# Seven wide products without a use, placed between the output projection and the up projection of a hybrid decoder layer

## The diff under test

TensorE's program gets seven products whose result nobody reads: `ones_r` as weights, the first 512 columns of `mgT_h` moving, into `fb[0]`. Four stand ahead of `residual_turn(1)`, three behind it and ahead of the up projection. They carry no wait and no semaphore.

```diff
+            def keep_warm(n):
+
+                for _ in range(n):
+                    pe.matmul(fb[0][:, :], ones_r[:, :], mgT_h[:, :, :].rearrange("p k t -> p (k t)")[:, 0:GRP], start=True, stop=True)
+
+            keep_warm(4)
             residual_turn(1)
+            keep_warm(3)
             for kf in range(KF):
                 up_tile(kf)
                 if kf == 2:
```

## The program it belongs to

```python
D_MODEL, SEQ, D_FF, FFN_CONV = 1024, 512, 2816, 3

def hybrid_mixer(...):
    ...
    return (ga * ya + gb * yb + gcg * yc) @ w_o

def conv_glu_ffn(xn, w_up, conv_ffn, w_down):
    h = causal_dwconv(xn @ w_up, conv_ffn)
    gate, up = jnp.split(h, 2, axis=-1)
    return (jax.nn.silu(gate) * up) @ w_down

def reference(x, ...):
    h = x
    for l in range(DEPTH):
        h = h + hybrid_mixer(rmsnorm(h, norm1_g[l]), ...)
        h = h + conv_glu_ffn(rmsnorm(h, norm2_g[l]), w_up[l], conv_ffn[l], w_down[l])
    return rmsnorm(h, norm_f)
```

## Where the time went without the edit

| | us |
|---|---|
| median of 3 runs | 502.45 |
| lowest and highest run | 501.64, 532.04 |
| profiled execution, its own time | 501.92 |
| its span, slowest core (4) | 500.0 |
| shortest span of its cores (2) | 427.7 |
| TensorE busy, core 4 | 467.4 (93%) |
| VectorE busy, core 4 | 289.0 (58%) |

### One profiled run, no edit

How to read it: one execution, slowest core, us unless ns; L and a number is a source line. 1 busy time by engine, 2 the same in 40 slices (tenths; PEclk the granted TensorE clock), 3 DMA queues, 4 the chain that set the end, 5 groups by cost and what they waited for, 6 DMA issues and landing times.

```text
span 500.0 us, 6224 instructions; the slowest of 8 cores (427.7 to 500.0 us)
## 1 busy us (share of the span) xinstructions
PE 467.4 (93%) x2254; PEld 389.7 (78%) x2254; DVE 289.0 (58%) x619; ACT 179.7 (36%) x368; POOL 136.6 (27%) x122
## 2 busy tenths in 40 slices
PE   6889997899999989988799999999999999999993
PEld 2657885788888867866688545899999999999851
DVE  3876999745665677769665557313222212343795
ACT  4515443226253655756467225100000000111671
POOL 3500121575335657985576000000000000000000
PEclk9799999999999989999899999755555555555798
DMA  7974220125221654568457599943455444455630
GB/s 226 302 278 153 86 84 14 71 84 173 82 85 41 222 180 149 193 212 271 168 165 227 172 296 360 320 149 131 159 168 169 155 129 147 159 169 168 197 140 21
DMA packets 13095, 83.41 MB, mean 167 GB/s; under 512 B 1542, under 2 KB 1798, under 8 KB 3594
## 3 DMA queue, kind: packets, MB, share of 16 engines
q1 hardware_dynamic: 13066, 83.02, 50.6%
HBM read 82.76 MB, written 0.26 MB: 166 GB/s over the span
## 4 chain that ended last, share of the span: by engine, by line
PE 72%; DVE 17%; POOL 5%; issue 2%; ACT 2%; DMA 2%; SPq 0%; DVEq 0%; ACTq 0%; POOLq 0%
PE acc L884 30%; PE acc L512 4%; PE acc L488 3%; DVE w_l L1292 3%; PE acc L458 3%; PE acc L490 3%; PE acc L489 3%; PE acc L460 3%; PE acc L459 3%; PE gb L904 3%; POOL w_l L1174 2%; PE gb L905 2%; DVE cy L1343 2%; PE gb L658 2%; DMA x_in<-xT_in 2%
## 5 line engine op out<-in xcount | busy, mean ns | idle before, releaser
L884 PE MATMUL acc<-r,ring 128*128 128x66 f32 x704 | 148.5, 417 | 0.0
L884 PEld LDWEIGHTS acc<-r,ring 128*128 128x128 f32 x704 | 148.3, 329 | 0.0
L920 ACT CAST w_h<-ring 128x512 fp32r<-128x512 f32 x188 | 110.0, 619 | 88.1 <-PE acc L490 42.0
L1292 DVE TENSOR_TENSOR w_l<-ring,w_h 128x512 fp32r<-128x512 f32 x94 | 80.5, 860 | 36.1 <-ACT w_h L920 35.8
L1174 POOL TENSOR_TENSOR w_l<-ring,w_h 128x512 fp32r<-128x512 f32 x54 | 76.2, 1415 | 53.2 <-ACT w_h L920 52.9
L1707 DVE TENSOR_TENSOR u_sb<-acc,rf_row 128x264 f32<-128x264 f32 x11 | 4.8, 433 | 100.1 <-PE acc L884 84.0
L488 PE MATMUL acc<-w_h,xw_h 128*128 128x512 f32 x96 | 44.4, 463 | 8.1 <-DVE w_l L1292 6.2
L458 PE MATMUL acc<-xg_h,w_h 128*128 128x512 f32 x112 | 46.7, 417 | 2.1 <-DVE w_l L1292 2.1
L1154 ACT ACTIVATE yth<-yc 128x128 f32<-128x128 f32 x11 | 3.4, 309 | 123.6 <-DVE yc L1716 123.6
L460 PE MATMUL acc<-xg_h,w_l 128*128 128x512 f32 x112 | 43.8, 391 | 0.0
L459 PE MATMUL acc<-xg_l,w_h 128*128 128x512 f32 x112 | 43.7, 390 | 0.0
(11 more groups left out here) (288 smaller groups left out, 662.7 us busy)
## 6 DMA issues: line engine op xcount, KB each, us to landing
ring<-wstream_in SPq DMA_DIRECT2D x74, 1024.0 KB, 5.4
x_in<-xT_in SPq DMA_DIRECT2D x4, 512.0 KB, 9.0
ring<-wstream_in SPq DMA_DIRECT2D x2, 512.0 KB, 9.9
msk<-masks_in SPq DMA_DIRECT2D x1, 832.0 KB, 7.7
xres<-xres_in SPq DMA_DIRECT2D x1, 264.0 KB
gf<-gf_in SPq DMA_DIRECT2D x1, 264.0 KB
amask<-amask_in SPq DMA_DIRECT2D x1, 256.0 KB, 21.6
out<-res SPq DMA_DIRECT2D x2, 128.0 KB, 2.5
```

Source lines behind the costliest of these rows:

```text
L884: mm = pe.matmul(acc[a % 2][:, c:c + ROWS], w[:, at_w:at_w + P], r32[:, k, :], start=k == 0, stop=k == KT - 1)
L920: act.copy(w_h[place(p)][:, piece_half(hf)], piece_raw(p, hf)).then_inc(sig["hi_ok"], 1)
L1292: dve.tensor_tensor(w_l[place(p)][:, c], piece_raw(p, 0), w_h[place(p)][:, c].bitcast(F32), ALU.subtract)\
```

## Forecast, written ahead of the run

Three cores at half rate in the up projection bound the kernel. With all at full rate: 430.9 for the slowest, plus 0.7 for the products, 1.9 outside the span and 0.1 for the median, 433.6 us; range 430 to 442.

## Timing with the edit

Faster: a run takes 13.5% less time than it did.

| us | before | with the seven products |
|---|---|---|
| median | 502.07 | 434.78 |
| executions | 501.64, 501.69, 502.45, 532.04 | 433.22, 434.11, 435.46, 462.47 |
| profiled execution, its own time | 501.92 | 433.22 |
| its span, slowest core | 500.0 (core 4) | 431.4 (core 5) |

The ratio is 0.865, 95% interval 0.861 to 0.869. One more execution of the change, 434.80, stands outside this table.

The account below looks back on a forecast made before the run.

Parts of the forecast that it names:

- What bounds the kernel: Slowest cores set the time: cores 3, 4 and 5 run the up projection at half rate, ending after 497.8 to 500.0 us.
- Narrow products keep the level they find: Up projection's 66-column products: five cores hold full rate for 79 us, three stay cut for almost 150 us.
- The wait ahead of the cut is the cause: TensorE's wait for VectorE's residual addition (0.68 us) before the second turn, ahead of narrow products, was where the level is lost.
- Each core is judged at its own moment: At the join before the up projection, chance decides: the moment seeing least of the wide products loses the level.
- A row of wide products where the longest idle was: At the second turn, the seven products resemble the output projection's mix, which held 1.00; all eight cores expected to keep rate.
- The price: Around the second turn: four products hidden under the residual addition, 0 us; three on the path, 0.69 us; 0.7 taken together.
- The sum: First up product to the end takes 114.7 us at full rate; slowest core ends at 430.9, plus 0.7 gives 431.6.
- The signs: Cores within 4 us, mean clock 0.97 or more, turn unmoved, first up product 0.7 us later, 704 products in 79 us.
- The rival of one core that still falls: At least one core still at half rate in the up projection: 503 to 505.5 us, chance 0.07.
- The rival of slow weights: In the up projection, weights at 275 GB/s a core would make 79 us into 87, time 442; chance 0.04.
- The rival of a lower clock: With all eight cores dense in the up projection, the clock falls: 459 us, chance 0.02.

Follow-up runs that it names:

- the pair of long waits: Kernel before with TensorE waiting for VectorE's diagonal of 1 / rms behind the second turn: empty 508.15 us; with four wide products ahead and thirteen behind the turn 436.23 us.
- the burst: The change without its seven products, 24 wide products behind the second up tile instead: 444.81 us.
- the product of 128 columns: The change with a single added product, ahead of the second turn, 128 columns instead of 512, none behind: 501.0 us.
- The narrow fill: The change with four float32 products of the up projection's narrow shape (66 moving columns) ahead of the second turn, none behind: 434.98 us.
- the one with 24 weight columns: The change with its four products ahead of the second turn at 24 weight columns instead of 128, none behind: 433.26 us.
- the first experiment: The change with only its four products ahead of the second turn, the three behind left out: 435.4 us.

## Afterwards

### Why the prediction was right, step by step

*What bounds the kernel: shown.* The time is set by single cores at half rate in the up projection. Before, 26% of cores are cut, and with none cut the same kernel reads 432.1 to 433.6 us.

*Narrow products keep the level they find: shown*, in both directions. In no profile did a core lose full rate once the up projection was 3 us old, and cut cores kept half rate until wide products came: those of the down projection some 150 us later, or a burst. So the plain reading of the Trainium skill's "What's actually happening" ("TensorE: Matmul & The Clock Gate"), that activity releases the half rate, holds here for rows of wide products and not for 147.5 us of unbroken narrow ones.

*The wait ahead of the cut is the cause: shown*, for the wait of this kernel by the runs that fill it alone (0 of 32, 32 and 80 cores), for a longer one by the pair of long waits, and the chance by core by the counts. It acts together with what stands next to it, since three or one behind the turn leave the wait whole and hold as well. The prediction gave the mechanism but sized nothing of it; I took more fill to be needed than is. One product of seven does most of it, 26% to 2%, and half a change, either half, does all of it as far as 32 cores can tell.

*"Each core is judged at its own moment": open, and narrower than it sounds.* Whether a core is cut is left to chance, but the place is not: on all eight cut cores of the three profiles that have some and no longer wait (three of the kernel before, three with the burst, two with the product of 128 columns), the rate falls 2.3 to 2.4 us behind the first up product. What draws the lot there no run shows. The stretches ahead of the cut are also a shade less alike than the prediction reads them: the second wait is 0.78 us on cores 0 and 4, but the first is 0.27 against 0.24. And the clock row has one 7, in its second slice, within the 25 that the prediction reads as 8 or more; nothing rests on it.

*"A row of wide products where the longest idle was": right in effect, wrong in the kind of work.* The narrow fill and the one with 24 weight columns hold as well.

*The price: 0 for the four, 0.69 for the three.* Measured 0.00 and 0.75. The 0.06 over come once and not with each product: one behind costs 0.28 to 0.29, ten 2.36.

*The sum: 114.7 us behind the first up product.* Measured 114.5, and 114.4 to 114.7 on all eight cores of every profile with three, one or four products. Core 5's first up product comes at 316.94, where the sum had 316.2 + 0.7. 431.6 was predicted for the span, 431.4 measured; the time outside is 433.22 - 431.4 = 1.8. So close a match is in part luck: the sum was for core 0, whose first up product came at 314.82, and core 5 happened to be as late as core 0 had been. The slowest core reaches the join at another time in each execution (its span is 431.4 to 433.7 in four of them), and the profiled one was the fastest. So the median of 434.78 lies 1.2 us above the 433.6, where I had put 0.1 for the step from the profiled time to the median; the four executions other than 462.47 have a median of 434.46.

*The signs.* Those on the turn, on the first up product, on the clock row and on 704 products in 78.9 us on each core came as written. Two were missed by a little: the cores end within 4.5 us of each other and not 4, and the least mean clock is 0.966 and not 0.97.

*The rival of one core that still falls: did not come* in four executions, 32 cores; at the 26% of the kernel before, 8 would have.

*The rival of slow weights: did not come.* With all eight cores at full rate core 5 still draws 290 GB/s with no idle, against core 0's 303.

*The rival of a lower clock: underestimated.* I gave it 0.02 and 459 us, and set against it that three cores of a die ran at 1.00. One of the change's five timed executions read 462.47, with cores 0 to 3 at 457.9 to 460.7 and the other die at 427.1 to 430.0. The kernel before has such an execution too (529.44, with all of cores 4 to 7 at 520.0 to 527.6; 532.04 is long enough for one), so it does not take the change to bring it. Two experiments had one each: 488.14 with the burst (cores 4 to 7 at 477.9 to 486.4) and 530.79 with one product behind the turn, whose core 3 took 529.0 and core 0 504.6. No profile of any of them was kept. The latter two cores lie so far above the 458 to 461 of the change's slower die that a cut core in that execution can't be ruled out; the 0 of 96 does not hold it. But the argument from one profile was weak: the 0.81 in the branch products above is on cores of both dies, and such stretches stand in the profiles of all four kernels that ran on that chip. The Trainium skill's limit of 13/16 once three cores of a die run dense matmuls ("TensorE: Matmul & The Clock Gate", "Seeing it yourself") has just this figure, 0.81. The traces agree that it exists and disagree that it always comes: over 320 to 385 us core 4 of the first experiment has 1.00 with all four cores of its die at work.

**A better version.** Four products ahead of the turn, none behind, is 0.75 us shorter on the path than the change and has cut 0 of 32 cores with 128 weight columns and 0 of 80 with 24. With the latter, ten executions read 432.02 to 434.58, median 433.26; on the same chip three uncut executions of the kernel before read 432.1, 432.7 and 432.79. By these times what is left to gain over it at this join is under 1 us.

**What stays open.** Why work behind the wait helps as much as work in it is not settled beyond the counts: 0 of 96 for one product behind (one execution left out, as said above) and 3 of 128 for one ahead may be the same chance. A shorter VectorE addition, which would shorten the wait with useful means, was not tried.

### What to carry to other kernels

On a program of several cores, look at each core's granted clock before anything else: one core at half rate sets the time, and a mean over cores or a profile of a lucky core hides it. Where products with few moving columns follow on a wait of TensorE, the wait decides the rate of the whole stage behind it; here three kinds of work under that wait cost nothing, as long as they fitted into it, and took the share of cut cores from 26% to none that was seen. Judge such a guard by counted cores over many executions and not by a median, since one product in place of four looked the same in four executions and failed in three of sixteen.

### What the runs showed that I had not expected

- A float32 stage of 66 moving columns runs 147.5 us without a gap at 0.50 and stays there; a row of 24 products of 512 columns brought 1.00 back 4.6 us after its start, on each of three cores.
- The cut comes at one place, 2.3 to 2.4 us behind the first up product on all eight cut cores looked into, though only one core in four is cut.
- One product of 0.23 us next to a wait of 0.94 takes a core's chance of being cut from 26% to 2%; one of 0.06 us leaves it at 23%.
- Products with 24 of 128 weight columns, and narrow float32 ones, hold the clock as well as full ones (0 of 80, 0 of 32).
- There is a third granted level, 0.81: in the branch products for 4 to 15 us at a time on one chip, and from within the down projection on for 19 and 23 us on two cores of another.
